# The sample's router products in the first half of the last output block, and one more weight piece ahead

### What does this kernel compute?

```python
u, va, q, k, vb = in_proj(x, ...)                   # rmsnorm, x @ w_in, gelu, norms of heads
s_a = chunk_mix(va, ws_m, bs)                       # spatial gating by 128-token chunks
o_b = attention(q, k, vb, lam)                      # differential attention, 4 heads
x = x + concat([u * s_a, rmsnorm(o_b)]) @ w_out     # the output product, 1024 x 1024
h = rmsnorm(x, g2)
pg = softmax(h @ r_g); le = h @ r_e                 # router: 4 groups, 16 experts, 20 columns
# a token goes to the best group's two best experts, of 16
x = x + sum over the two of gate * (silu(h @ w_gate[e]) * (h @ w_up[e])) @ w_down[e]
```

### What does the change do?

Five edits. TensorE: the sample's `logit_parts` moves from after step 0 of the second half to behind `part_counts`, after step 4 of the first, and its `logit_sums` from after step 2 of the second half to the end of the first. `first_index` and the first half of tile 3's router products move from after step 6 of the second half to behind the block, in the place of two filler products. VectorE: the sample's `chosen` and the add of tile 3's first half go ahead of the sample's `scaled`, and `turned` of tile 3's first half ahead of `places`. ScalarE: the copy of the sample's parts goes ahead of the store of the sample's rows. SP: the wait ahead of piece 16 goes; a wait for the last store of rows stands ahead of piece 17, so that pieces 17 and 18 wait for it.

```diff
--- before.py
+++ after.py
@@ -478,8 +478,8 @@
 
                         sp.wait_ge(*k_stored.at("k"))
                         sp.wait_ge(*v_stored.at("v"))
-                    if i == N_DENSE + 2:
-                        sp.wait_ge(*hs_in[0].at("hs", "m", 0))
+                    if i == N_DENSE + 3:
+                        sp.wait_ge(*h_last.at("h"))
                     if i == N_DENSE + 5:
                         sp.wait_ge(*hs_in[1].at("hs", "m", 1))
                     at = l * W_LAYER + i
@@ -1121,17 +1121,13 @@
                         turn_rows("x", TP, read[SAMPLE_OUT].at("y", 0, TP))
                     if (n, k) == (0, 4):
                         part_counts()
-                    if (n, k) == (1, 0):
                         logit_parts(TP)
-                    if (n, k) == (1, 2):
+                    if (n, k) == (0, KD - 1):
                         logit_sums(TP)
                     if (n, k) == (1, 3):
                         pe.wait_ge(*read["S0"].at("y", 0, TP - 1))
                         turn_half("x", TP - 1, 0)
                         token_ranks(range(NT - 1))
-                    if (n, k) == (1, KD - 2):
-                        first_index()
-                        logits(TP - 1, (0,))
 
                 out_rows(1, after_second)
                 turn_out(TP)
@@ -1139,7 +1135,8 @@
                 turn_rows("x", 1, read["S1"].at("y", 1, 1))
                 sample_out(after_sample)
                 out_rows(TP - 1, after_last)
-                keep_busy(2)
+                first_index()
+                logits(TP - 1, (0,))
                 pe.wait_ge(*read["S1"].at("y", 1, TP - 1))
                 turn_half("x", TP - 1, 1)
                 keep_busy(2)
@@ -1446,8 +1443,8 @@
                     if t == TP:
                         logit_parts(2)
                     if t == SEQ[-1]:
+                        logit_parts(TP)
                         store_rows(TP)
-                        logit_parts(TP)
                     for n in range(2 if t < TP else 1):
                         act.wait_ge(*read["F" if t < EARLY else f"S{n}" if t < TP else SAMPLE_OUT].at("y", n, t))
                     square("ss2", t, first=(m == 0))
@@ -1957,11 +1954,12 @@
                 higher_of(2)
                 lower_of(2)
                 by_size()
+                chosen(TP)
+                add_out(0, TP - 1)
                 scaled(TP)
-                add_out(0, TP - 1)
-                chosen(TP)
                 higher_of(TP)
                 lower_of(TP)
+                turned(TP - 1, (0,))
                 dve.wait_ge(*full["I"].at("ranks", NT - 2))
                 places((slice(0, (TP - 1) * E), slice(TP * E, NT * E)), NT - 2)
                 places_ahead(slice(0, NT))
@@ -1970,7 +1968,6 @@
                     hot(m, slice(TP, NT), label)
 
                 early_hot(0, "first")
-                turned(TP - 1, (0,))
                 dve.wait_ge(*full["I"].at("first"))
                 vec.tensor_reduce(work[:, 0:1], bank("I")[:, 0:3], AX.X, ALU.add).then_inc(*read["I"].inc("first"))
                 dve.wait_ge(*read["I"].at("first"))
```

### What did one profiled run look like?

How to read it: one execution, slowest core, us unless ns; L and a number is a source line. 1 busy time by engine, 2 the same in 40 slices (tenths; PEclk the granted TensorE clock), 3 DMA queues, 4 the chain that set the end, 5 groups by cost and what they waited for, 6 DMA issues and landing times.

```text
span 974.0 us, 13929 instructions
## 1 busy us (share of the span) xinstructions
PE 932.0 (96%) x5122; PEld 452.6 (46%) x5122; DVE 397.3 (41%) x1007; ACT 245.9 (25%) x493; POOL 190.9 (20%) x263
## 2 busy tenths in 40 slices
PE   9999999999999999999799999999999989999991
PEld 6444445556446443334454344455564454343330
DVE  2403225666455662111343122456673754611123
ACT  2111346642011021111131113766221011111110
POOL 2333201331100211110134032022220021111101
PEclk9999999999997999999999999999999989999996
DMA  9716003351016899998842060134210359999966
GB/s 345 279 37 269 1 1 136 87 174 44 22 44 240 333 414 399 402 408 348 313 165 76 21 249 1 58 110 162 68 44 22 150 199 406 399 374 405 421 256 232
DMA packets 39198, 197.51 MB, mean 203 GB/s; under 512 B 7097, under 2 KB 7225, under 8 KB 23249
## 3 DMA queue, kind: packets, MB, share of 16 engines
q1 hardware_dynamic: 19456, 136.03, 35.1%
q0 software_dynamic: 15312, 45.72, 13.7%
q10 hardware_dynamic: 4352, 14.76, 4.3%
HBM read 176.20 MB, written 28.84 MB: 211 GB/s over the span
## 4 chain that ended last, share of the span: by engine, by line
PE 87%; DMA 4%; DVE 4%; issue 2%; ACT 2%; DVEq 0%; ACTq 0%; POOL 0%; POOLq 0%
PE ps L714 78%; PE ps L712 8%; DMA qk<-y_rows 1%; DMA hT<-h_rows,igat 1%; DMA h_rows<-qk 1%; PE ps L730 1%; DMA cat<-y_rows 1%; DMA y_rows<-hn,isca 0%; DVE x L2127 0%; DVE hT L1575 0%; DVE tmp L1653 0%; DVE tmp L1708 0%; ACT L1404 0%; ACT L1358 0%; ACT L1392 0%
## 5 line engine op out<-in xcount | busy, mean ns | idle before, releaser
L714 PE MATMUL ps<-ring,hT 128*128 128x512 f32 (+3 forms) x1312 | 397.1, 584 | 0.9 <-ACT ring L1408 0.6
L714 PEld LDWEIGHTS ps<-ring,hT 128*128 128x128 f32 (+2 forms) x1312 | 150.5, 152 | 197.1 <-issue 193.6
L714 PE MATMUL ps<-ring,cat 128*128 128x512 f32 (+2 forms) x560 | 183.1, 599 | 0.0
L714 PEld LDWEIGHTS ps<-ring,cat 128*128 128x128 f32 (+2 forms) x560 | 65.3, 157 | 79.1 <-issue 77.4
L2121 DVE TENSOR_TENSOR hT<-ps,par 128x512 f32<-128x512 f32 x52 | 33.8, 686 | 154.3 <-PE ps L712 151.4
L655 POOL DMA_INDIRECT y_rows<-hn,isca x26 | 27.1, 1042 | 228.9 <-ACT hn L1486 225.3
L534 POOL TENSOR_TENSOR st<-st,half 128x1 f32<-128x1 f32 (+3 forms) x60 | 64.1, 1069 | 11.1 <-POOL st L532 10.9
L532 POOL TENSOR_SCALAR st<-st 128x1 f32<-128x1 f32 (+3 forms) x60 | 15.2, 253 | 236.4 <-DVE st L1596 84.2
L1596 DVE TENSOR_REDUCE st<-sqj 128x8 f32<-128x512 f32 x20 | 13.5, 681 | 111.5 <-ACT sqj L1320 111.5
L714 PE MATMUL ps<-hT,ring 128*128 128x512 f32 x128 | 57.1, 599 | 0.7 <-DVE tmp L1653 0.7
L1486 ACT COPY hn<-ps 128x1024 f32<-128x1024 f32 x24 | 24.3, 1012 | 94.5 <-PE ps L714 94.5
(11 more groups left out here) (278 smaller groups left out, 1169.2 us busy)
## 6 DMA issues: line engine op xcount, KB each, us to landing
ring<-in_w SPq DMA_DIRECT2D x84, 1024.0 KB
kc<-in_w SPq DMA_DIRECT2D x10, 1024.0 KB
vc<-in_w SPq DMA_DIRECT2D x10, 1024.0 KB
v<-in_w SPq DMA_DIRECT2D x10, 1024.0 KB
kva<-in_w SPq DMA_DIRECT2D x10, 1024.0 KB
kc<-in_ck POOLq DMA_DIRECT2D x32, 256.0 KB, 3.6
vc<-in_cv POOLq DMA_DIRECT2D x32, 256.0 KB, 3.3
h_rows<-qk ACTq DMA_DIRECT2D x10, 512.0 KB, 2.6
```

The costliest lines, as they stand in the source:

```text
L714: ins = pe.matmul(out, lhsT, rhs, start=start, stop=stop, skip_group_check=loose)
```

### What were the times without the change?

| | us |
|---|---|
| median of 3 runs | 975.54 |
| lowest to highest | 972.54 to 976.73 |
| profiled execution, its time | 975.66 |
| its span | 974.0 |
| TensorE (PE) busy | 932.0 (96%) |
| VectorE (DVE) busy | 397.3 (41%) |
| ScalarE (ACT) busy | 245.9 (25%) |
| GpSimd (POOL) busy | 190.9 (20%) |
| granted clock, mean | 0.98 |

### What was expected?

One core, span 974.0 us, with TensorE's work 87% of the chain of waits. Later turns of slot 1, 1.6 us in the first layer and 1.5 in the second, gave 975.7 + 3.1 = 978.8 us; range 971.5 to 983.8.

### What happened to the run time?

About level: a run takes 0.49% more time than it did.

| | us |
|---|---|
| before, median of 8 runs | 974.34 (972.54 to 976.73) |
| changed, median of 8 runs | 978.96 (976.74 to 981.69) |
| ratio, with 95% interval | 1.0049 (1.003 to 1.0068) |
| profiled execution of the change, its time and span | 976.74, 975.0 |

The change costs 4.6 us, just under the half per cent that a measurement tells from no change; the interval excludes a gain. The profiled execution is the fastest of the eight, so its span says little about the size; the stretch that was changed does. First its timeline in the first layer (as in the earlier trace rows: start us, us, engine, line; in brackets the idle time ahead and what ended it).

A forecast was written before the change was run, and what follows sets the result against it.

The forecast's parts named there:

- 1 and 2, the gain: TensorE's last block ends near 300.0, not 303.0; VectorE's add of the last half tile ends 2.5 us sooner.
- 3, the store: Sample rows' store, issued at 295.6 behind three weight pieces, takes 8.0 us and lands at 303.6.
- 4, the first gather: Gather of the first slot goes at 304.65, not 302.36; products on its rows 2.0 and 2.3 us later; TensorE idles about 5.
- 5, the low clock: From the gathered rows' products to the turn of slot 1: clock low for most products, 15.0 us; turns 1.6 and 1.5 later.
- 6: Last store takes about 3 us on an empty queue; the second layer's 2.7 us idle goes, already inside the 1.5.
- The sum: Over both layers, 1.6 + 1.5 = 3.1 us slower: 978.8 us.
- A: Sample rows' store waits for all three pieces, landing after 10.1 us: 983.8 us; chance 0.20.
- B: Sample rows' store goes whole behind the rest of one piece, landing at 301.0: 973.7 us; chance 0.14.
- C: Sample rows' store is quick, 2.6 to 3.1 us, and TensorE's clock stays up: 969.7 us; chance 0.10.
- D: Third piece is held by something else on SP's queue; store meets two pieces, sum about 0; chance 0.06.

The follow-up runs named there:

- the mend: The change with the sample's rows scaled straight after the experts' order, ahead of the choice, all else as in the change: ratio 0.994 against the kernel before.
- the two later profiles: Second profiles, without timing, of the kernel before and of the changed kernel: turns of slot 1 at 31.0 and 30.6, and 31.8 and 34.0 us after the experts' order.
- after_again: The second profile of the changed kernel, nothing altered, no timing: sample's store 8.2 and 10.5 us, turns of slot 1 at 31.8 and 34.0 us.
- four_ahead: The change with one more weight piece, four instead of three, issued ahead of the last store: ratio 1.0035 against the kernel before.
- the mend with fillers: The change with the sample's rows scaled first, plus 8 filler products in TensorE's idle time before the gathered rows' products: ratio 0.9915, 966.72 us.
- the two halves of the change: The change's TensorE, VectorE and ScalarE orders with SP's old waits: 0.9973; the kernel before with SP's new waits alone: 0.9933.

### Why the prediction came out as it did

978.8 was predicted, 978.96 measured. By its own steps:

- **1 and 2, the gain.** Held, but for a sum that decided nothing: M at 294.2 and the 5.5 us behind it make 299.7 for the first gather, not 301.1. The add of the last half tile came 2.7 us sooner against the first piece (2.5 forecast), the store 2.6 later against the order, and none of the gain got past the wait for the first gather.
- **3, the store.** Right in mechanism, taken too small: 8.4 and 9.1 us to landing (8.2 and 10.5 in the second profile) for 8.0. In the second layer it was my upper end of 8.6 to 10.1 and once more than that. That the mend, which moves only the scaling and with it the store, gives back all of the loss shows the cause.
- **4, the first gather.** From landing to the gather's issue 1.06 was taken; counted the same way it was 1.15 and 1.09 (303.10 less 293.55 and 8.4; 785.59 less 775.40 and 9.1). From the gather to the products it was 4.3 (303.10 to 307.40, 785.59 to 789.93), not 4.97. That term was too large by 0.7 and made up for the store in the first layer and for part of it in the second. The idle time is 5.7 and 6.4, for "about 5".
- **5, the low clock.** Held: products at half clock in both layers, and 15.4 and 15.05 us from them to the turn, for 15.0.
- **6.** Held: last store 2.6 us, no idle time at the turn in the second layer. It missed one thing: the wait of the earlier trace rows had left a low clock behind it, so turning the rows took 1.97 us before and takes 1.09 now. Some of the loss comes back there.
- **The sum.** By the profiles the turns come 1.8 and 2.0 us later than before (1.6 and 1.5 forecast); the two later profiles give 0.8 and 3.4. That is 3.8 and 4.2 in sum, and the medians lie 4.6 apart, not 3.1: the loss was taken 1.5 too small. The turns of the first profile show 0.7 of that, most of it behind the second layer's store (9.1 for 8.0); where the rest lies, these profiles do not show. That 978.8 met 978.96 so closely is luck: the runs of before that I reckoned from (975.54) were 1.2 us above the later median of 974.34.
- **The rivals.** A's landing time was reached twice, in the second layers of after_again and four_ahead (10.5); whether the pieces had to be in there is not told apart, in the first layer of four_ahead they had not. B is out: it gives the store 5.4 us, and 7.2 with two pieces and 8.4 with three were measured. The Trainium skill (DMA: Bandwidth & Descriptors, Queues, rings and completion order) has the engines take turns between queues by whole packets. B took a whole piece for such a packet, while the profile counts some 140 packets to a piece (188 in 1.41 MB). The trace agrees with turns from 4 us after the store's issue on, when both queues move; for the 4 us before it does not. C asks for a quick store and a clock that stays up: the mend with fillers has both, and is 8.3 us below before where C's sum had 6.0. D is out, the third piece went at 293.09.

What I did not see is that the two halves of the change were each worth a gain alone (0.9973, a small one, and 0.9933) and only their sum a loss. The last store is quick with either half, so that gain counts once; and the orders move the sample's store back by 2.6 us, and the queue puts the third piece in front of it.

### What carries over to other kernels?

When a step is moved back, look at what its DMA will find in the queues at its new time: a small store issued behind large loads takes their time as well, 8.4 us instead of 3.1 here, and an engine that had five microseconds to spare has none. Move the instruction that a store waits for ahead of a choice or a sum that only the same engine needs. And with a hold on loads, count how many bytes it releases at once, and what is issued next: with three pieces released instead of two, the gather behind them took back the whole gain here.

### What was not expected of the hardware?

- A 512 KB store behind 1 MB loads on another queue took 3.1, 4.2, 7.2, 8.4 and 8.5 us from issue to landing in the first layer, with none to four of them ahead of it or with it: it levels off there. In the second layer it was 3.7, 3.8, 7.2, 9.1 and 10.5.
- Behind three loads such a store moved no byte for 4 us, then went side by side with them.
- A gather of 128 rows took 6.8 us from issue to use with three such loads in flight and 4.2 to 5.2 with two.
- The granted clock of the first layer's stretch was low for 10.2 us in both profiles of the kernel before and not at all in three profiles of kernels whose TensorE rows up to there are the same. In one of the three the program differs from the kernel before only behind the point where the clock fell. What decides it is open.
